# Expert blocks of 32 tokens on four column groups instead of 64 on two

### What does this kernel compute?

```python
def moe(h, w_router, router_bias, w1, w3, w2):
    idx, gate = route(ht, w_router, router_bias)     # two experts a token
    order = jnp.argsort(idx.reshape(-1))             # choices sorted by expert
    # every expert's choices are padded to whole blocks, blk_e is a block's expert
    def expert_block(args):
        e, tok, g = args
        xb = ht[tok]
        hid = jax.nn.silu(xb @ w1[e]) * (xb @ w3[e])
        return (hid @ w2[e]) * g[:, None]
    yb = lax.map(expert_block, (blk_e, slot_tok, slot_gate))
    return jnp.zeros_like(ht).at[slot_tok].add(yb)
```

### What was edited?

A block has 32 tokens instead of 64 (`BLK`), gathered as 128 quarter rows of 1 KB. TensorE works on four column groups of 32: a matmul has 32 columns of weights loaded and 256 columns streamed, where it had 64 and 512. Pool copies the gathered rows to a second tile, `XS`, and issues the next gather behind that copy; TensorE transposes from `XS`, with full 128 by 128 transposes, and does so in the middle of the first product instead of behind it. VectorE alone copies the transposed rows out. W1 and W3 are copied to their fixed place in quarters instead of halves. ScalarE and VectorE read the table of blocks once a block, into registers. The result of a block leaves in one store instead of two. In the router, the matmuls that find the row numbers are four times as many, each with 32 columns loaded; the steps that fill the tables are changed in size only and left out here.

```diff
@@ -49,8 +49,10 @@
 DEEP = [TILES, LT]
 SUB = P // 2
 DEEP_SUB = [2 * TILES, 2 * LT]
-MAXB = [2 * TILES * P // SUB + NE, 2 * LT * P // SUB + NE]
-MINB = [2 * TILES * P // SUB, 2 * LT * P // SUB]
+BLK = P // 4
+DEEP_BLK = [4 * TILES, 4 * LT]
+MAXB = [2 * TILES * P // BLK + NE, 2 * LT * P // BLK + NE]
+MINB = [2 * TILES * P // BLK, 2 * LT * P // BLK]
 WSLOT = 4096
 GRID_W = 64
 PAIRS = DH // 4
...
-            XT = shared("XT", [P, KT, SUB])
-            XG = shared("XG", [P, D // 2])
-            YO = shared("YO", [P, 512])
-            SIL = shared("SIL", [P, FE // 2])
-            HID = shared("HID", [P, FE // 2])
-            HTT = shared("HTT", [P, FE // P, SUB])
-            GT = shared("GT", [P, 512])
-            shared("past_HT", [P, KT * TOK - 2816])
+            XT = shared("XT", [P, KT // 4, P])
+            XG = shared("XG", [P, D // 4])
+            XS = shared("XS", [P, D // 4])
+            YO = shared("YO", [P, D // 4])
+            SIL = shared("SIL", [P, FE // 4])
+            HID = shared("HID", [P, FE // 4])
+            HTT = shared("HTT", [P, P])
+            GT = shared("GT", [P, D // 4])
...
         def gather(pool, L):
-            src = (h2d[L][:, :] if L == 0 else h2d[L][0:SEQ, :]).rearrange("t (h n) -> (t h) n", h=2)
+            src = (h2d[L][:, :] if L == 0 else h2d[L][0:SEQ, :]).rearrange("t (h n) -> (t h) n", h=4)
             pool.indirect_dma_start(out=XG[:, :], out_offset=None, in_=src,
                                     in_offset=bass.IndirectOffsetOnAxis(ap=icur[:, 0:1], axis=0)
                                     ).then_inc(xg_in[L], 16)
...
                     for q in range(q0, q1):
                         for h in range(2):
-                            ins = pe.matmul(FOUND[h * SUB:(h + 1) * SUB, :], LANE[:, q, :], BLOCK[:, q, 0:cells],
-                                            start=(q == 0), stop=(q == 2 * NT - 1), tile_position=(0, h * SUB))
+                            for g in range(4):
+                                rows = slice(g * BLK, (g + 1) * BLK)
+                                ins = pe.matmul(FOUND[rows, h, :],
+                                                LANE[:, q, h * BLK:(h + 1) * BLK], BLOCK[:, q, 0:cells],
+                                                start=(q == 0), stop=(q == 2 * NT - 1), tile_position=(0, g * BLK))
                     return ins
...
-            PUV, PHB, PYO = PS[:, 0, :], PS[:, 1:3, 0:2 * SUB], PS[:, 5, :]
-            PXT = [PS[:, 3 + c, 0:4 * SUB] for c in range(2)]
+            PUV, PHB, PYO = PS[:, 0, 0:FE // 2], PS[:, 1, 0:P], PS[:, 5, 0:D // 4]
+            PXT = PS[:, 3, 0:2 * P]
+            QUARTER = WSLOT // 4
...
-                with pool.Fori(1, n + 1) as b:
+                def take_rows(b, after_turn):
+                    pool.wait_ge(xg_in[L], b * 16 + 16)
+                    if after_turn:
+                        pool.wait_ge(xg_turned[L], b)
+                    pool.sem_inc(rows_seen[L], 1)
+                    pool.tensor_copy(XS[:, :], XG[:, :]).then_inc(xs_set[L], 1)
+                def next_rows(b, after_turn):
                     cell = cell_of(pool, L, b)
-                    pool.wait_ge(xg_in[L], b * 16)
-                    pool.wait_ge(xg_turned[L], b)
-                    pool.wait_ge(info_ready[L], 1)
+                    take_rows(b - 1, after_turn)
                     pool.tensor_copy(icur[:, :], IDX[:, bass.ds(cell, 1)]).then_inc(idx_set[L], 1)
                     pool.wait_ge(info_ready[L], 1)
+                    pool.wait_ge(xs_set[L], b)
                     pool.wait_ge(idx_set[L], b)
                     gather(pool, L)
-                pool.wait_ge(xg_in[L], n * 16 + 16)
+                pool.wait_ge(info_ready[L], 1)
+                next_rows(1, False)
+                with pool.Fori(2, n + 1) as b:
+                    next_rows(b, True)
...
                 def turn_x(b):
-                    pe.wait_ge(xg_in[L], b * 16 + 16)
-                    pe.sem_inc(rows_seen[L], 1)
-                    for k in range(KT // 2):
-                        for h in range(2):
-                            rows = slice(h * SUB, (h + 1) * SUB)
-                            ins = pe.transpose(PXT[h][:, k * SUB:(k + 1) * SUB], XG[rows, k * P:(k + 1) * P],
-                                               ident[rows, rows])
+                    pe.wait_ge(xs_set[L], b + 1)
+                    for k in range(2):
+                        ins = pe.transpose(PXT[:, k * P:(k + 1) * P], XS[:, k * P:(k + 1) * P], ident)
                     ins.then_inc(xg_turned[L], 1)
                 def turn_hid(b):
                     pe.wait_ge(hid_ready[L], b + 1)
                     pe.sem_inc(hid_seen[L], 1)
-                    for k in range(2):
-                        for g in range(2):
-                            rows = slice(g * SUB, (g + 1) * SUB)
-                            ins = pe.transpose(PHB[:, g, k * SUB:(k + 1) * SUB], HID[rows, k * P:(k + 1) * P],
-                                               ident[rows, rows])
-                    ins.then_inc(hid_turned[L], 1)
+                    pe.transpose(PHB, HID[:, :], ident).then_inc(hid_turned[L], 1)
                 def up(load, half_way):
                     for k in range(KT):
-                        if k % 4 == 0:
-                            pe.wait_ge(w3_placed[L], load * 2 + (1 + k // 4))
-                            pe.wait_ge(w1_placed[L], load * 2 + (1 + k // 4))
-                        for g in range(2):
-                            ins = pe.matmul(PUV[g * SUB:(g + 1) * SUB, :], XT[:, k, :],
-                                            W13[:, :, k, g * (FE // 2):(g + 1) * (FE // 2)], start=(k == 0), stop=(k == KT - 1),
-                                            tile_position=(0, g * SUB))
+                        if k % 2 == 0:
+                            pe.wait_ge(w3_placed[L], load * 4 + (1 + k // 2))
+                            pe.wait_ge(w1_placed[L], load * 4 + (1 + k // 2))
+                        for g in range(4):
+                            ins = pe.matmul(PUV[g * BLK:(g + 1) * BLK, :], XT[:, k % 2, k // 2 * BLK:(k // 2 + 1) * BLK],
+                                            W13[:, :, k, g * P:(g + 1) * P], start=(k == 0), stop=(k == KT - 1),
+                                            tile_position=(0, g * BLK))
                         if k == 3:
                             half_way()
                     ins.then_inc(up_done[L], 1)
@@ -1609,10 +1622,11 @@
                     for k in range(FE // P):
                         if k == FE // P // 2:
                             pe.wait_ge(w2_placed_high[L], load + 1)
-                        for c in range(2):
-                            at = k * D + c * 512
-                            ins = pe.matmul(PYO[c * SUB:(c + 1) * SUB, :], HTT[:, k, :], W2[:, at:at + 512],
-                                            start=(k == 0), stop=(k == FE // P - 1), tile_position=(0, c * SUB))
+                        for g in range(4):
+                            at = k * D + g * 256
+                            ins = pe.matmul(PYO[g * BLK:(g + 1) * BLK, :], HTT[:, k * BLK:(k + 1) * BLK],
+                                            W2[:, at:at + 256], start=(k == 0), stop=(k == FE // P - 1),
+                                            tile_position=(0, g * BLK))
                     ins.then_inc(down_done[L], 1)
...
-                def block_step(b, before, y_taken):
+                pe.reg_mov(expert_before, 0)
+                def block_step(b, y_taken):
                     load = expert_of(pe, b)
+                    before = pe.snap(expert_before, min_val=0, max_val=NE - 1)
                     pe.wait_ge(xTa[L], b + 1)
-                    pe.wait_ge(xTb[L], b + 1)
                     pe.wait_ge(hid_ready[L], b)
-                    up(load, lambda: turn_hid(b - 1))
-                    turn_x(b + 1)
+                    def half_way():
+                        turn_hid(b - 1)
+                        turn_x(b + 1)
+                    up(load, half_way)
                     pe.wait_ge(hT_ready[L], b)
...
+            class Schedule:
+                def __init__(self, eng, name):
+                    self.eng = eng
+                    self.expert = [eng.alloc_register(f"{name}_expert{i}_of_layer{L}") for i in range(3)]
+                    self.home = [eng.alloc_register(f"{name}_home{i}_of_layer{L}") for i in range(2)]
+                    for r in self.expert[0:2]:
+                        eng.reg_mov(r, 0)
+                    eng.reg_mov(self.home[0], 0)
+                    self.placed = [eng.alloc_register(f"{name}_placed{i}_of_layer{L}") for i in range(2)]
+                    for r in self.placed:
+                        eng.reg_mov(r, 1)
+                def load(self, b):
+                    self.eng.reg_load([self.expert[2], self.home[1]], INFO[0:1, bass.ds(b * 3 + (3 + EXPERT), 2)])
```

(127 more changed lines are left out.)

99 lines of the change are left out of this document (52 added, 47 removed).

### What did one profiled run look like?

The page is one execution under the profiler, slowest core; times in us unless marked ns, Lnnn a source line. Parts: engine busy times, 40 slices in busy tenths (PEclk is TensorE's granted clock), DMA queues, the critical chain, the costliest instruction groups (busy, mean ns, idle before and its releaser), DMA issues. The chain is left out here.

```text
span 1502.7 us, 23087 instructions
## 1 busy us (share of the span) xinstructions
PE 1378.5 (92%) x6936; PEld 631.6 (42%) x6937; DVE 751.1 (50%) x1442; ACT 483.2 (32%) x771; POOL 127.3 (8%) x176
## 2 busy tenths in 40 slices
PE   4999998999988999999999899899999698998992
PEld 2655553445443233333333344488744232332330
DVE  2699999977763221222111553367647352232324
ACT  3201010144314442433232340266523143253322
POOL 0000000001221010010010300000003000000011
PEclk9999999899988999999999999899999799999996
DMA  9645481738059999699734500230093799999944
GB/s 348 224 149 186 173 306 50 285 115 294 29 215 372 393 397 390 241 336 323 287 126 157 201 1 0 42 72 2 2 358 131 277 345 396 396 374 398 396 173 164
DMA packets 163844, 342.73 MB, mean 228 GB/s; under 512 B 9120, under 2 KB 34320, under 8 KB 163792
## 3 DMA queue, kind: packets, MB, share of 16 engines
q1 hardware_dynamic: 146464, 298.03, 54.9%
q0 software_dynamic: 7440, 25.43, 4.7%
q10 hardware_dynamic: 9888, 18.62, 3.6%
HBM read 311.80 MB, written 30.24 MB: 228 GB/s over the span
## 5 line engine op out<-in xcount | busy, mean ns | idle before, releaser
L1600 PE MATMUL PS<-WR,XT 128*64 128x512 f32 x1760 | 414.8, 615 | 27.7 <-DVE WR L1736 18.1
L1600 PEld LDWEIGHTS PS<-WR,XT 128*64 128x64 f32 x1760 | 127.7, 141 | 264.3 <-issue 208.7
L1669 ACT ACTIVATE WR<-WR 128x2048 f32 x90 | 168.9, 1906 | 153.3 <-issue 144.7
L1748 DVE TENSOR_TENSOR HID<-PS,SIL 128x256 f32<-128x256 f32 x55 | 23.4, 425 | 365.6 <-ACT SIL L1680 363.6
L1614 PE MATMUL PS<-WR,HTT 128*64 128x512 f32 x880 | 201.0, 599 | 1.9 <-DVE HTT L1824 1.4
L1251 PE MATMUL PS<-HT,RING 128*128 128x512 f32 (+1 forms) x480 | 159.2, 494 | 0.6 <-DVEq L1375 0.5
L1736 DVE COPY WR<-WR 128x2048 f32 x90 | 108.2, 1229 | 95.8 <-DMA WR<-in_moe_w 38.9
L1399 DVE SCALAR_TENSOR_TENSOR AR<-AR,cols 128x783 f32 (+3 forms) x131 | 122.6, 936 | 0.0
L1251 PEld LDWEIGHTS PS<-HT,RING 128*128 128x128 f32 x480 | 90.9, 190 | 67.0 <-issue 61.1
L1399 DVE SCALAR_TENSOR_TENSOR ROWS<-AR,cols,ROWS 128x783 f32<-128x783 f32 (+2 forms) x123 | 115.1, 936 | 0.0
L1981 PE MATMUL PS<-RING,HT 128*128 128x512 f32 x224 | 99.5, 601 | 4.0 <-DVE HT L525 2.7
(11 more groups left out here) (260 smaller groups left out, 1410.4 us busy)
## 6 DMA issues: line engine op xcount, KB each, us to landing
WR<-in_moe_w SPq DMA_DIRECT2D x192, 1024.0 KB, 15.0
RING<-in_w_mod SPq DMA_DIRECT2D x24, 2048.0 KB, 15.0
moe_out<-YO ACTq DMA_DIRECT2D x110, 128.0 KB
RING<-in_conv_pw SPq DMA_DIRECT2D x16, 512.0 KB, 5.3
moe_out<-HT SPq DMA_DIRECT2D x16, 512.0 KB, 8.4
RING<-in_attn_w_qkv SPq DMA_DIRECT2D x3, 2048.0 KB, 12.5
ROWS<-rows_of_layer SPq DMA_DIRECT2D x11, 512.0 KB, 6.1
RING<-in_conv_pw SPq DMA_DIRECT2D x2, 2048.0 KB, 10.6
```

Source lines behind the costliest of these rows:

```text
L1600: ins = pe.matmul(PUV[g * SUB:(g + 1) * SUB, :], XT[:, k, :], W13[:, :, k, g * (FE // 2):(g + 1) * (FE // 2)], start=(k == 0), stop=(k == ...
L1669: return nc.scalar.activation(to, src, ACT.Copy)
L1748: nc.vector.tensor_tensor(HID[:, :], PUV[:, FE // 2:FE], SIL[:, :], ALU.mult).then_inc(hid_ready[L], 1)
```

### How fast was the old version?

| what | value |
|---|---|
| time, median of 3 runs | 1502.29 us |
| span of the profiled execution | 1502.7 us |
| TensorE busy | 1378.5 us, 92% |
| VectorE busy | 751.1 us, 50% |
| ScalarE busy | 483.2 us, 32% |
| GpSimd busy | 127.3 us, 8% |
| moved by DMA | 342.73 MB, mean 228 GB/s |
| first expert product (L1600), matmul records | 1760, 414.8 us |
| second expert product (L1614), matmul records | 880, 201.0 us |

### Did it help?

The edit cost 10.3% of the run time.

The kernel after takes 1657.2 us (median of four runs, 1656.18 to 1664.16) against 1502.72 us (1499.95 to 1506.07): 154.5 us more, a ratio of 1.1035 with a 95% interval of 1.1009 to 1.1061. The prediction was 1484 us, with 1535 us as the upper end.

What follows compares the result with a forecast made beforehand. Pool's loop of gathered rows was to bound layer 0 and nearly match layer 1's weight transfers; 2 and 15 us less there, 5 less for tails and finer pieces, 4 more in the router: about 18 less, 1484 us (1448 to 1535).

Steps and rivals of the forecast that it cites:

- fewer padded rows: Expert stages: 32-token blocks cut each expert's padding by half a 64-token block for about half the experts, near 56 and 39 blocks.
- TensorE's block of 6.2 us: Expert stages: half of 11.6 us, 5.8, plus 0.4 for wider transposes; layer 0 would take 347 us, about 24 less.
- The sum: Whole kernel: layer 0 some 2 us less, layer 1 15 less, tails and finer pieces 5 less, router 4 more; 1484 us.
- The path: Block loop in the expert stages: copy aside 0.35 us, index copy and pause 0.94, gather's landing 5.4 under load, about 6.7.
- Pool's loop: Gathering rows on Pool: about 6.7 us a turn, 7.5 with unshortened landing, over TensorE's 6.2; takes most of layer 0's gain.
- The strongest way to the other side: Gather on Pool: landing does not shorten, each block waits 7.5 us, 95 blocks take 712 us against 657; near 1555 us.
- finer pieces: Expert weights handled in smaller pieces: perhaps 5 us less, together with shorter tails.
- shorter tails: Tails: perhaps 5 us less, together with finer weight pieces.
- tails and router: Outside the expert stages: shorter tails and finer weight pieces perhaps 5 us less, longer row-number search in the router 4 more.

### Why was the prediction wrong?

The prediction said: fewer padded rows, near 56 and 39 blocks; about 6.2 us of TensorE a block; a loop of gathered rows on Pool that gives most of it back; some 18 us less in the sum, 1484 us. The kernel took 1657.2.

The main cause is a loop that the prediction did not list: the result of a block is emptied from PSUM into one tile, and the next block's may be written only when the store of the last has landed. In two cases beside the weights' transfers, 9.21 and 9.52 us pass from a store's issue to that moment (591.28 to 600.49 us and 621.17 to 630.69 us); over all 48 waits the median is 9.1. With 0.6 us from the start of emptying to the issue that makes about 10 us a turn. Blocks of 64 tokens came every 11.6 us, and no wait for a store is recorded in the kernel before. Blocks of 32 should come every 6.2 and do not: 220.0 us of such waits, and since the same engine's copies for TensorE stand behind the wait in program order, TensorE waits too. With two result tiles and nothing else changed the waits are gone and the kernel takes 1565.18 us: 92 of 154.5 us.

The change also made the landing itself later. The semaphore events show a store of the kernel before, 64 pieces of 2 KB, end in 16 parts, and the new store, 128 pieces of 1 KB laid out by four column groups, in 4. Beside the weights' transfers in layer 0 the two stores of an old block, 256 KB, had landed 6.75 us after the first issue (median), the new one, 128 KB, 9.46 us after its issue. With 0.6 us for emptying the old landing would make a turn of about 7.4 us, an estimate from twice the bytes. Whether a single tile would still bind with a store cut as before, and how the 92 us divide between tile and cut, was not tried.

Point by point:

- Blocks: 57 and 40 measured, 56 and 39 said, so the saving of rows came as expected.
- TensorE's block of 6.2 us: 6.09 us in the kernel after where no weights come in (second products at 610.20 and 616.29 us), 6.25 and 6.33 with two tiles each for results and rows. The size was right, and its consequence was always small: 56 intervals of 6.09 to 6.33 us are 341 to 354 us, against 359.0 us for the 31 intervals before. Half-size blocks need half the streaming but nearly as much time for transposes (0.33 and 0.38 us a block, 0.34 and 0.46 before).
- The sum set turns against blocks in layer 0 (56 against 32) but turns against intervals in layer 1 (39 turns, 22 intervals). Counted by intervals in both, its 6.6 and 6.7 us a turn give some 4 us more in layer 0 and 20 less in layer 1, nearly the same total; the slip did not matter.
- The path. The prediction took the gather as the one transfer that a block has to wait for; the store goes out once a block too, has its own single tile, and lands later (5.6 us is the median landing of the gathers between 550 and 620 us with two result tiles, against 9.46 for the store). The sum puts its wait at nothing; the runs show 220.0 us of waits for it and 92 us of time. This is the step that failed.
- Pool's loop, 6.7 us a turn, 7.5 if the landing did not shorten: a real limit, but second in line. With the store out of the way turns of 6.9 to 8.2 us are seen between 550 and 620 us, and a second tile for the gathered rows then takes off 23.5 us; with the single result tile left in place the time falls by 5.7, which is not clear of the noise. The strongest way to the other side was this loop, with 1555 us; the kernel with two result tiles, where it binds, took 1565.18. That these are near is chance: of the 62 us by which this is above the kernel before, the second row tile takes off only 23.5, and leaving out most of ScalarE's copies of the weights another 21.4.
- The copies of the weights: the prediction counted some gain for finer pieces ("perhaps 5" us together with shorter tails) and no cost. ScalarE's copies at a change of expert (3.9 us of W1 in quarters, 3.71 in halves before, and 1.91 of W2) fitted into a block of 11.6 us beside its other work, and do not into one of 6.3: two blocks at a change take 8.05 and 6.79 us. With two tiles each for results and rows, leaving out seven eighths of these copies took the kernel from 1541.7 to 1520.32 us, and layer 0 from 383.5 to 363.7. What the finer pieces alone do was not tried.
- The parts outside the two stages, tails and router, took 14.3 us less (854.6 against 868.9), 8.2 of it between the last HID of layer 0 and the first of layer 1; the prediction had some 1 us less for them and the finer pieces together. Why stays open.

The sum from first to last block, in us:

| kernel | layer 0 | layer 1 | the rest of the span |
|---|---|---|---|
| before | 359.0 | 274.8 | 868.9 |
| after | 460.1 | 339.7 | 854.6 |
| two result tiles | 398.4 | 313.0 | 855.6 |
| and two row tiles | 383.5 | 301.5 | 854.2 |
| and an eighth of ScalarE's weight copies | 363.7 | 298.5 | 855.4 |

Of the 154.5 us the wait for the store with its single tile makes 92.0, the loop of the gathered rows 23.5 and ScalarE's copies 21.4; 17.6 us stay open. In layer 0 the three losses (the wait for the store, the loop of the gathered rows, ScalarE's copies) account for 96.4 of 101.1 us. In layer 1 they account for 41.2 of 64.9; the other 23.7 us are open. All transfers together ran at a mean of 383 GB/s between 1200 and 1400 us before and at 350 with two tiles of both kinds, and the queue of the weights moved 68.60 and 63.24 MB in that time. So that stage does not get its weights as fast, but whether smaller pieces or later freed places cause it was not tried.

The Trainium skill, in "Trainium Kernel Development and Optimization", section Best Practices, asks to "Double-buffer for performance" so that transfers and computing overlap. These runs agree: the second result tile gave 92 us back at blocks of 32. At 11.6 us a block the single tile showed no wait.

The Trainium skill, in "DMA: Bandwidth & Descriptors", section "Anatomy of one DMA — SWDGE (gpsimd) path", fits the time of one transfer issued by GpSimd as 2.0 us plus bytes at 436 GB/s, most of the fixed part being the receipt of the write. Taken over to the 131,072 bytes of a store, which ScalarE issues here, that is an estimate of 2.3 us. The trace has 3.27 us without the weights' transfers (median of 19 stores of layer 0) and 9.46 beside them, and the measurement decides.

### What carries over to other kernels?

When a step is made smaller, list every transfer that happens once a step and has one buffer, and compare its whole turn (fill, issue, landing under the traffic of that stretch) with the new step: a turn that was hidden becomes the pace. Measure the landing of the new layout and do not scale the old one by its bytes: here half the bytes in another layout landed later. The wait costs more than itself where an engine stands in it in front of work that others need. Fixed work at a change of state, such as copying the next expert's weights, does not shrink with the step and has to fit into the shorter one too.

### What did the runs show of the hardware?

- A wait costs TensorE twice. After a gap of 4.45 us it was granted half its clock (0.50, 1.2 GHz) and took 3.64 us for work that takes 1.91 at the higher level of 2.4 GHz. The windows of the two stages, first of the kernel after, then with two result tiles, have the sum (columns as in the windows above):

```profile
459.00:919.00 460.00, 369.75 (x5528) 197.59 (x5532) 98.16 (x220) 132.65 (x242) 84.22 (x167) 0.91 0.65 237
1283.00:1622.00 339.00, 262.60 (x3835) 139.14 (x3839) 103.08 (x225) 103.39 (x152) 69.57 (x122) 0.91 0.78 284
```

```profile
457.00:855.00 398.00, 348.12 (x5514) 187.81 (x5512) 98.55 (x219) 132.95 (x242) 88.09 (x167) 1.00 0.75 275
1221.00:1534.00 313.00, 250.76 (x3831) 132.31 (x3831) 102.98 (x226) 105.00 (x153) 68.75 (x122) 0.95 0.85 307
```

  For the same matmuls TensorE was busy for 632.35 us (369.75 and 262.60) at a mean granted clock of 0.91, and for 598.88 us (348.12 and 250.76) at 1.00 and 0.95: 33 us. How much of it is in the 92 that the second tile gave back is not separated.
- The landing of a store beside the weights' transfers followed its cut and not its bytes (medians of layer 0, from the first issue to the last update of the count). Two stores of 64 pieces of 2 KB, each ending in 16 parts, took 6.75 us together; one of 128 pieces of 1 KB, ending in 4 parts, 9.46 us; two of 64 pieces of 1 KB, ending in 2 parts each, 13.49 us. Without the weights the second kind took 3.27 us.
- Each of four column groups of 32 streams nearly as fast as each of two of 64: a block's second product, 256 columns in 8 records a group, takes 1.91 us, and that of twice the rows, 512 columns in 8 records a group, took 3.65 in the trace of the kernel before.
